# Both halves of the next head's projection in one run, ahead of the weight transposes

## The chip, the cores and the metric

The kernel runs on one core of a Trainium2 chip. The metric is the time of one execution on the device in microseconds (us), and the time before is the median of three runs. All durations below come from one profiled execution. PE is TensorE's matmul stream and PEld its weight loads, DVE is VectorE, ACT is ScalarE, POOL is GpSimd, SP is the engine that issues most transfers.

## The reference, cut to what matters

One layer of a decoder is computed for 1024 prompt tokens and 8 sample tokens. The part that the change touches is the projection to queries, keys and values and the differential attention of the prompt, eight heads of two 64-wide maps each:

```python
h = _rms_norm(x, p['g_mix'], RMS_EPS)
z = h @ p['w_in']
q = _rope(z[..., OFF_Q:OFF_K].reshape(B, T, N_HEADS, 2, HEAD_DIM), pos)
k = _rope(z[..., OFF_K:OFF_V].reshape(B, T, N_HEADS, 2, HEAD_DIM), pos)
v = z[..., OFF_V:OFF_G].reshape(B, T, N_HEADS, 2 * HEAD_DIM)
...
s = jnp.einsum('bqhcd,bkhcd->bhcqk', q, k).astype(jnp.float32) * (HEAD_DIM ** -0.5)
p = jax.nn.softmax(s, axis=-1)
a = p[:, :, 0] - lam * p[:, :, 1]
return jnp.einsum('bhqk,bkhe->bqhe', a.astype(v.dtype), v)
```

Behind the attention come the pooling branch, the gates, the output projection and the MLP, which the change leaves as they are.

## The kernel before

Each engine has a program of its own, written out by hand; engines meet through semaphores, and an engine that waits holds up everything behind it in its own program. The order of the work is the order of the code: no scheduler moves anything.

The heads are worked one behind the other. While head h is attended, head h + 1 is projected. `head` on TensorE (line 969 on, called for heads 0 to 6; the last head has a function of its own) goes through nine steps s = 0 to 8, one for each block of 128 queries and one to finish:

- `scores` (L896, with the mask L900): the scores of query block s against all keys up to it, in two maps.
- `values` (L928): the product of the weights of block s - 2 with the values; it reads the transposed weights aT, which ACT copies out of PSUM.
- `project` (L839): 128 tokens of the next head's projection, in two halves of 12 matmuls (128x384), which add up in one PSUM bank.
- `weight_transposes` (L919): the weights of block i = s - 1 are turned block by block, up to four into bank_t[0] (r = 0) and from block i = 4 on the rest, up to four, into bank_t[1] (r = 1). ACT copies both to SBUF (`weight_copy`, L1443).
- `turn_qk` (L861, L862; "the turn"): the rotated queries and keys of block t = s - 1 of the next head are transposed, also into bank_t[1] (the last of them, t = 7, into another bank). ACT and DVE take their high and low parts out (L1420, L1931).
- `out_transposes` (L936), in step 3 of heads 1 to 6: the output of the head before is transposed in two groups of four, the first into bank_t[1], before the turn; ACT copies it out (`on_out`, L1459).

The bank bank_t[1] is thus shared by the second weight group, the turn and the first output group, and the turn waits for whoever used it last. With t = 4, 5, 6 this is the weight copy of the same step (`s_atc`), in step 3 (t = 2) of heads 1 to 6 it is `on_out` of the same step (`s_one`), else it is the turn of the step before (`s_qklo`), with t = 7 a projection's bank. ACT's own order in a step is:

```python
if s < NTT:
    exps(h, s, 0)
    exps(h, s, 1)
if s >= 2:
    o_out(h, par, s - 2)
...
    weight_copy(h, s - 1, 0)
...
    weight_copy(h, s - 1, 1)
...
    o_squares(h, par, s - 2)
...
    on_out(h - 1, 0)
...
    qk_high(h + 1, 1 - par, s - 1, turn_bank(s - 1))
```

`exps` are the exponentials (L1436), `o_out` takes the values' result out (L1448), `o_squares` squares it (L1453), `qk_high` copies the turn (L1420).

Of the kernel before, what the change touches and what calls it, by code (L numbers as in the profile page):

```python
# [18 lines left out]
NTT = SEQ // P  # L19
# [80 lines left out]
def need(eng, sem, value):  # L100

    if isinstance(value, int) and value <= 0:
        return
    eng.wait_ge(sem, value)


def decoder_layer(nc, ins, outs):
# [209 lines left out]
    with ExitStack() as ctx:  # L317
# [64 lines left out]
        def rows(t):  # L382
            return P if t < NTT else DEC

        def toks(t):
            return slice(t * P, t * P + rows(t))
# [14 lines left out]
        def z_of(hp, t):  # L401

            if hp == 0 and t < NTT:
                return first_z(t)
            return ps[:, 3] if t == 1 else ps[:, 5] if t == NTT else bank_z
# [5 lines left out]
        def z_before(hp, t):  # L411

            before = {0: -1, 1: 0, 2: 1, NTT: 2}.get(t, t)
            return 9 * hp + before

        def turn_bank(t):
            return ps[:, 3] if t == NTT - 1 else bank_t[1]
# [396 lines left out]
        def _(pe):  # L814
# [12 lines left out]
            def project(hp, t, half):  # L827

                n = rows(t)
                bank = z_of(hp, t)  # L830
                if half == 0:
                    need(pe, s_zfree, z_before(hp, t) if hp else t - 1)
                    if hp and t == 1:
                        pe.wait_ge(s_qklo, 8 * hp)
                for kt in range(4 * half, 4 * half + 4):
                    if t == 0 and kt % 2 == 0:
                        pe.wait_ge(s_wlo, WQ * hp + kt // 2 + 1)
                    for m, (a, w) in enumerate(((h_hi, w_hi), (h_hi, w_lo), (h_lo, w_hi))):
                        mm = pe.matmul(bank[0:n, 0:3 * P], a[:, kt, toks(t)], w[:, :, kt, :],  # L839
                                       start=(kt == 0 and m == 0), stop=(kt == KT - 1 and m == 2))  # L840
                if half == 1:
                    mm.then_inc(s_z, 1)
                elif t == (NTT - 1 if hp else NTT):
                    mm.then_inc(s_wq, 1)
# [14 lines left out]
            def qk_transposes(hp, par, t, bank=bank_t[1]):  # L859
                pe.wait_ge(s_qk, 9 * hp + t + 1)  # L860
                pe.transpose(bank[:, 0:P], q_nat[:], ident[:])  # L861
                pe.transpose(bank[:, P:2 * P], kv_st[:, par, t, 0], ident[:]).then_inc(s_qkt, 1)  # L862

            def first_scores(h, par):

                pe.wait_ge(s_qklo, 8 * h + 2)
                need(pe, s_exp, 16 * h)
                for i in range(2):
                    o, n = first_col(h, i), (i + 1) * P
                    for m, (q, k) in enumerate(((qk_hi, qk_hi), (qk_lo, qk_hi), (qk_hi, qk_lo))):  # L870
                        for c in range(2):
                            part = slice(HD * c, HD * c + HD)
                            pe.matmul(bank_s[:, c, o:o + n], q[part, par, 0, i * P:(i + 1) * P], k[part, par, 1, 0:n],
                                      start=(i == 0 and m == 0), stop=(m == 2), skip_group_check=(i == 1))
                for i in range(2):
                    o = first_col(h, i) + i * P
                    for c in range(2):
                        pe.matmul(bank_s[:, c, o:o + P], identb[:], mask[:], start=False, stop=True,
                                  skip_group_check=True).then_inc(s_s, 1)

            def scores(h, par, i):

                pe.wait_ge(s_qklo, 8 * h + (NTT if i == (2 if h == HEADS - 1 else 4) else i + 1))
                need(pe, s_exp, 16 * h + 2 * (i - 1 if h == HEADS - 1 and 2 <= i <= 3 else i))
                if h == HEADS - 1 and i == 2:
                    pe.wait_ge(s_zl, HEADS - 1)
                if i == 4 and h < HEADS - 1:
                    pe.wait_ge(s_zfree, z_before(h + 1, NTT))
                    pe.wait_ge(s_zl, h + 1)
                diag, o = i // 4, first_col(h, i)  # L890
                for b in range(1 + diag):
                    n = min(512, (i + 1) * P - 512 * b)
                    for m, (q, k) in enumerate(((qk_hi, qk_hi), (qk_lo, qk_hi), (qk_hi, qk_lo))):
                        for c in range(2):
                            part = slice(HD * c, HD * c + HD)
                            pe.matmul(bank_s[:, c, o + 512 * b:o + 512 * b + n], q[part, par, 0, i * P:(i + 1) * P],  # L896
                                      k[part, par, 1, 512 * b:512 * b + n], start=(m == 0),
                                      stop=(m == 2))
                for c in range(2):
                    pe.matmul(bank_s[:, c, o + i * P:o + (i + 1) * P], identb[:], mask[:], start=False, stop=True,  # L900
                              skip_group_check=True).then_inc(s_s, 1)
# [21 lines left out]
            def values(h, par, i):  # L923
                pe.wait_ge(s_atc, 12 * h + ROUNDS[i + 1])
                pe.wait_ge(s_zfree, 9 * h + i + 1)
                need(pe, s_oe, 8 * h + i)
                for k in range(i + 1):
                    mm = pe.matmul(bank_o[:, 0:P], aT[:, i % 2, k * P:(k + 1) * P], kv_st[:, par, k, 1],  # L928
                                   start=(k == 0), stop=(k == i))
                mm.then_inc(s_o, 1)  # L930

            def out_transposes(h, par, r, banks):
                if r == 0:
                    pe.wait_ge(s_on, h + 1)
                for t in range(4 * r, 4 * r + 4):
                    mm = pe.transpose(banks[r][:, (t - 4 * r) * P:(t - 4 * r + 1) * P],  # L936
                                      o_st[:, par, t], ident[:])
                mm.then_inc(s_ont, 1)
# [30 lines left out]
            def head(h, par, normed):  # L969

                def turn_qk(t):

                    if t == 0:
                        need(pe, s_atc, 12 * h)
                    elif t == NTT - 1:
                        pe.wait_ge(s_zfree, z_before(h + 1, 2) + 1)
                    elif t >= 4:
                        pe.wait_ge(s_atc, 12 * h + ROUNDS[t] + 2)
                    else:
                        pe.wait_ge(s_qklo, 8 * (h + 1) + t)  # L980
                    if t == 2 and normed:
                        pe.wait_ge(s_one, 2 * h - 1)
                    qk_transposes(h + 1, 1 - par, t, turn_bank(t))

                for s in range(NTT + 1):
                    if s == 0:
                        first_scores(h, par)
                    elif 2 <= s < NTT:
                        scores(h, par, s)
                    if 2 <= s < NTT:  # L990
                        values(h, par, s - 2)
                    elif s == 0 and normed:
                        values(h - 1, 1 - par, NTT - 1)
                    if s < NTT:
                        project(h + 1, s, 0)
                    if s == NTT:
                        values(h, par, s - 2)
                    if s == 1 and not normed:
                        pe.wait_ge(s_qklo, NTT)
                    if s >= 1:  # L1000
                        weight_transposes(h, s - 1, 0, True)
                    if s >= 5:
                        weight_transposes(h, s - 1, 1, True)
                    if normed and s == 3:
                        pe.wait_ge(s_qklo, 8 * (h + 1) + 2)
                        out_transposes(h - 1, 1 - par, 0, bank_t[::-1])
                    if s < NTT:
                        project(h + 1, s, 1)
                    if s == 0 and not normed:
                        project_samples(1)  # L1010
                    if s >= 1:
                        turn_qk(s - 1)
                    if s == NTT and h + 2 < HEADS:
                        project_samples(h + 2)
                    if normed and s == 3:
                        pe.wait_ge(s_atc, 12 * h + ROUNDS[2] + 1)
                        out_transposes(h - 1, 1 - par, 1, bank_t[::-1])
# [1750 lines left out]
```

## Time and profile before

| what | us |
|---|---|
| median of 3 runs (1653.74 to 1654.89) | 1653.92 |
| the profiled execution's own time | 1654.19 |
| its span in the trace | 1652.4 |
| PE busy | 1634.4 (99%) |
| DVE busy | 1122.8 (68%) |
| ACT busy | 722.4 (44%) |

The span is what the trace covers; the time holds 1.8 us more that lie around it. Matmuls overlap in the array, so a row's duration is longer than the distance to the next row's start; what a matmul costs in a stream is that distance. Heads 0 to 6 fill about 60 to 477 us, the last head follows, and from about 545 us on come stages that the change does not touch.

### The profile page before, as it was taken

Reading aid. Unit: us, or ns where it says so; the run is one execution under the profiler, and the core shown is the slowest. Engines: PE = TensorE matmul, PEld = TensorE weight load, DVE = VectorE, ACT = ScalarE, POOL = GpSimd, SP = SyncE. Lnnn points to the kernel's source line nnn. Section 1 sums busy time; section 2 is a strip of 40 time slices with the busy share of each in tenths; the row PEclk is TensorE's granted clock in tenths of the full one; section 3 lists DMA queues with packets and bytes.
Section 4 is the critical chain, followed back from the end, with each engine's and each line's share of the span. In section 5 each row is a group of like instructions: output and inputs, shape, how many; then the busy total and the mean of one; then the engine's idle time right before and its main releaser. Section 6 shows DMA issues by size and latency. Waiting matters only on the chain.

```text
span 1652.4 us, 30770 instructions
## 1 busy us (share of the span) xinstructions
PE 1634.4 (99%) x12396; PEld 1587.4 (96%) x12396; DVE 1122.8 (68%) x1813; ACT 722.4 (44%) x1474; POOL 113.5 (7%) x180
## 2 busy tenths in 40 slices
PE   8999999999999999999999999999999999999997
PEld 7899999999989999999999999999999999999997
DVE  6666666666665888864444467776777786868685
ACT  5355554555564321554322354333433544444452
POOL 3211211221210000000000000000000000000001
PEclk9999999999999999999999999999999999999999
DMA  6202201220204557475111322444444824343323
GB/s 200 65 2 77 78 27 52 78 58 21 72 17 155 172 167 267 161 268 190 52 58 58 103 64 97 141 142 152 148 148 153 306 83 154 136 158 128 99 79 129
DMA packets 153071, 194.75 MB, mean 118 GB/s; under 512 B 7642, under 2 KB 121370, under 8 KB 150874
## 3 DMA queue, kind: packets, MB, share of 16 engines
q1 hardware_dynamic: 138352, 160.59, 30.1%
q10 hardware_dynamic: 14578, 32.20, 5.4%
q8 instruction: 99, 1.62, 0.4%
q14 instruction: 42, 0.34, 0.1%
HBM read 148.86 MB, written 44.13 MB: 117 GB/s over the span
## 4 chain that ended last, share of the span: by engine, by line
PE 97%; DVE 2%; ACT 0%; issue 0%; DMA 0%; DVEq 0%; POOL 0%; ACTq 0%; POOLq 0%
PE ps L1245 36%; PE ps L963 27%; PE ps L839 17%; PE ps L928 4%; PE ps L896 3%; PE ps L919 2%; PE ps L1298 1%; PE ps L1355 1%; PE ps L900 1%; PE ps L855 1%; PE ps L823 1%; PE ps L1061 1%; PE ps L936 0%; PE ps L861 0%; PE ps L862 0%; PE ps L1369 0%
## 5 line engine op out<-in xcount | busy, mean ns | idle before, releaser
L839 PE MATMUL ps<-w_hi,h_hi 128*128 128x384 f32 x520 | 184.5, 355 | 0.0
L839 PE MATMUL ps<-w_hi,h_lo 128*128 128x384 f32 x520 | 175.9, 338 | 0.0
L839 PE MATMUL ps<-w_lo,h_hi 128*128 128x384 f32 x520 | 175.2, 337 | 0.0
L1245 PE MATMUL ps<-d_hi,m_hi 128*128 128x258 f32 x784 | 158.7, 284 | 0.5 <-DVE x L2499 0.4
L1245 PE MATMUL ps<-d_lo,m_hi 128*128 128x258 f32 x784 | 159.2, 284 | 0.0
L1245 PE MATMUL ps<-d_hi,m_lo 128*128 128x258 f32 x784 | 158.2, 283 | 0.0
L1436 ACT ACTIVATE prob<-ps,nbias 128x256 f32<-128x256 f32 (+7 forms) x128 | 95.0, 742 | 127.7 <-DVE nbias L1942 125.3
L1245 PEld LDWEIGHTS ps<-d_hi,m_hi 128*128 128x128 f32 x784 | 121.6, 190 | 1.0 <-DVE x L2499 0.7
L1245 PEld LDWEIGHTS ps<-d_hi,m_lo 128*128 128x128 f32 x784 | 122.3, 190 | 0.0
L1245 PEld LDWEIGHTS ps<-d_lo,m_hi 128*128 128x128 f32 x784 | 121.9, 190 | 0.0
L1681 ACT ACTIVATE m_hi<-m_pair 128x512 fp32r<-128x512 f32 (+1 forms) x128 | 76.7, 600 | 102.7 <-PE ps L1245 88.6
L2332 DVE TENSOR_TENSOR m_lo<-m_pair,m_hi 128x512 fp32r<-128x512 f32 (+1 forms) x128 | 83.8, 654 | 51.1 <-ACT m_hi L1681 49.9
L1939 DVE TENSOR_REDUCE mx<-ps 128x1 f32<-128x256 f32 (+7 forms) x128 | 96.0, 750 | 20.0 <-PE ps L900 20.0
L1681 ACT ACTIVATE m_hi<-m_sum 128x512 fp32r<-128x512 f32 (+1 forms) x96 | 57.8, 602 | 109.6 <-PE ps L1245 83.7
L1245 PE MATMUL ps<-t_hi,m_hi 128*128 128x258 f32 x512 | 103.6, 284 | 0.0
L1245 PE MATMUL ps<-t_hi,m_lo 128*128 128x258 f32 x512 | 103.4, 283 | 0.0
L1245 PE MATMUL ps<-t_lo,m_hi 128*128 128x258 f32 x512 | 103.4, 283 | 0.0
L1534 ACT ACTIVATE w_hi<-w_raw 128x1024 fp32r<-128x1024 f32 x42 | 44.4, 1056 | 133.6 <-PE ps L963 117.8
L839 PEld LDWEIGHTS ps<-w_hi,h_hi 128*128 128x128 f32 x520 | 97.4, 187 | 1.1 <-DVE kv_st L1927 0.2
L963 PE MATMUL ps<-h_hi,w_hi 128*128 128x344 f32 x456 | 98.4, 324 | 0.0
L839 PEld LDWEIGHTS ps<-w_lo,h_hi 128*128 128x128 f32 x520 | 97.6, 188 | 0.6
L839 PEld LDWEIGHTS ps<-w_hi,h_lo 128*128 128x128 f32 x520 | 96.9, 186 | 0.7
(299 smaller groups left out, 4048.4 us busy)
## 6 DMA issues: line engine op xcount, KB each, us to landing
ff_combination_scratch<-ff_st SPq DMA_DIRECT2D x14, 1806.0 KB, 7.1
d_raw<-ff_combination_scratch ACTq DMA_DIRECT2D x21, 1032.0 KB, 7.3
w_raw<-in_w_in SPq DMA_DIRECT2D x41, 512.0 KB, 5.5
kv_pages<-in_cache_k SPq DMA_DIRECT2D x32, 512.0 KB, 5.2
kv_pages<-in_cache_v SPq DMA_DIRECT2D x32, 512.0 KB, 4.7
m_pair<-in_w_up SPq DMA_DIRECT2D x16, 1024.0 KB, 9.7
m_pair<-in_w_down SPq DMA_DIRECT2D x24, 512.0 KB, 5.1
out<-kv_st SPq DMA_DIRECT2D x16, 512.0 KB
```

What stands on the lines that cost most here:

```text
L823: mm = pe.transpose(first_h_bank(t, r)[:, k * n:(k + 1) * n], x_nrm[0:n, t % 2, kt * P:(kt + 1) * P], ident[0:n, 0:n])
L839: mm = pe.matmul(bank[0:n, 0:3 * P], a[:, kt, toks(t)], w[:, :, kt, :], start=(kt == 0 and m == 0), stop=(kt == KT - 1 and m == 2))
L896: pe.matmul(bank_s[:, c, o + 512 * b:o + 512 * b + n], q[part, par, 0, i * P:(i + 1) * P], k[part, par, 1, 512 * b:512 * b + n], start=(m ...
L919: mm = pe.transpose(bank_t[r][:, (k - 4 * r) * P:(k - 4 * r + 1) * P], prob[:, i % 2, 0, k * P:(k + 1) * P], ident[:])
L928: mm = pe.matmul(bank_o[:, 0:P], aT[:, i % 2, k * P:(k + 1) * P], kv_st[:, par, k, 1], start=(k == 0), stop=(k == i))
L963: mm = pe.matmul(ps[:, SET[sp] + c, 0:CH], w, a[:, c * CH:(c + 1) * CH], start=(first and m == 0), stop=(last and m == 2))
L1245: mm = pe.matmul(acc[:, c], w[:, kt], a[:, kt % kts, c * CW:(c + 1) * CW], start=(opens and kt == 0 and m == 0), stop=(kt == n - 1 and m = ...
L1436: act.activation(prob[:, i % 2, c, 0:n], bank_s[:, c, o:o + n], ACT.Exp, bias=nbias[:, i % 2, c:c + 1], scale=SCALE, accum_out=sums[:, i, ...
L1534: act.activation(w_hi[:, lp], w_raw[:, lp], ACT.Copy).then_inc(s_whi, 1)
L1681: act.activation(weight_place(k)[0], weight_source(k), ACT.Copy).then_inc(s_mhi, 1)
L1939: dve.tensor_reduce(mx[:, i % 2, c:c + 1], bank_s[:, c, o:o + n], AX_X, ALU.max).then_inc(s_mx, 1)
L2332: dve.tensor_tensor(lo, weight_source(k), hi.bitcast(F32), ALU.subtract).then_inc(s_mlo, 1)
```

## The change

In steps 1 to 7 of heads 0 to 6 the second half of the projection moves ahead, directly behind the first half; the weight transposes, in step 3 the first output transposes, and the turn come behind it. In steps 0 and 8 nothing moves. No instruction is added or removed and no wait is changed.

```diff
@@ -993,6 +993,7 @@
                         values(h - 1, 1 - par, NTT - 1)
                     if s < NTT:
                         project(h + 1, s, 0)
+                        project(h + 1, s, 1)
                     if s == NTT:
                         values(h, par, s - 2)
                     if s == 1 and not normed:
@@ -1004,8 +1005,6 @@
                     if normed and s == 3:
                         pe.wait_ge(s_qklo, 8 * (h + 1) + 2)
                         out_transposes(h - 1, 1 - par, 0, bank_t[::-1])
-                    if s < NTT:
-                        project(h + 1, s, 1)
                     if s == 0 and not normed:
                         project_samples(1)
                     if s >= 1:
```

TensorE's program in step 5 of a head, before; prob are the weights to be transposed, q_nat and kv_st the rotated queries and keys of the turn, wT_copied is the semaphore of ACT's weight copies:

```order
L919 MATMUL ps<-ident,prob 128x128 [waits wT_copied,weights_ready]
L919 MATMUL ps<-ident,prob 128x128 x3
L919 MATMUL ps<-ident,prob 128x128 [waits qk_lo_ready]
L839 MATMUL ps<-w_hi,h_hi 128x384
...
L839 MATMUL ps<-w_hi,h_lo 128x384
L861 MATMUL ps<-ident,q_nat 128x128 [waits qk_rotated,wT_copied]
L862 MATMUL ps<-ident,kv_st 128x128
```

The same place in the changed program:

```order
L839 MATMUL ps<-w_hi,h_lo 128x384
L919 MATMUL ps<-ident,prob 128x128 [waits wT_copied,weights_ready]
L919 MATMUL ps<-ident,prob 128x128 x3
L919 MATMUL ps<-ident,prob 128x128 [waits qk_lo_ready]
L861 MATMUL ps<-ident,q_nat 128x128 [waits qk_rotated,wT_copied]
L862 MATMUL ps<-ident,kv_st 128x128
```

The twelve matmuls that stood between the last weight transpose and the turn stand ahead of the first weight transpose now. Steps 6 and 7 read alike, with one and two transposes more.

TensorE's program in step 3 of heads 1 to 6, before; o_st is the output of the head before, onT_out the semaphore of ACT's `on_out`:

```order
L919 MATMUL ps<-ident,prob 128x128 x2
L936 MATMUL ps<-ident,o_st 128x128 [waits o_normed,qk_lo_ready]
L936 MATMUL ps<-ident,o_st 128x128 x3
L839 MATMUL ps<-w_hi,h_hi 128x384
...
L839 MATMUL ps<-w_hi,h_lo 128x384
L861 MATMUL ps<-ident,q_nat 128x128 [waits qk_rotated,onT_out,qk_lo_ready]
L862 MATMUL ps<-ident,kv_st 128x128
```

And in the changed program:

```order
L919 MATMUL ps<-ident,prob 128x128 x2
L936 MATMUL ps<-ident,o_st 128x128 [waits o_normed,qk_lo_ready]
L936 MATMUL ps<-ident,o_st 128x128 x3
L861 MATMUL ps<-ident,q_nat 128x128 [waits qk_rotated,onT_out,qk_lo_ready]
L862 MATMUL ps<-ident,kv_st 128x128
```

Here the turn follows the first output transposes directly.

## Rows read from the trace of the kernel before

**Rows 1.** The page: span, and busy time by engine.

```profile
span 1652.4 us, 30770 instructions
...
PE 1634.4 (99%) x12396; PEld 1587.4 (96%) x12396; DVE 1122.8 (68%) x1813; ACT 722.4 (44%) x1474; POOL 113.5 (7%) x180
```

**Rows 2.** PE's list of waits: us in total, times, longest.

```profile
PE ps L936 <- ACT aT L1443: 1.5, 1, 1.5
```

**Rows 3.** Windows, head 4 and a late stretch: length, busy by engine, clock, DMA.

```profile
299.76:359.40 59.64, 59.64 (x480) 55.61 (x478) 39.21 (x98) 30.86 (x86) 12.39 (x20) 1.00 0.19 54
487.00:491.00 4.00, 3.45 (x29) 2.81 (x28) 2.87 (x7) 2.52 (x7) 0.00 (x0) 1.00 0.00 0
```

**Rows 4.** Timeline of PE, head 3, step 7: start, duration, operation, count.

```profile
284.39 0.50 PE L896 MATMUL ps<-qk_hi 64*128 64x512 f32 x2
...
287.42 0.42 PE L839 MATMUL ps<-w_hi,h_hi 128*128 128x384 f32 x1
...
289.60 0.93 PE L919 MATMUL ps<-ident,prob 128*128 128x128 f32 x7
...
292.47 0.27 PE L861 MATMUL ps<-ident,q_nat 128*128 128x128 f32 x1
```

**Rows 5.** Timeline of PE, head 3, step 8.

```profile
294.25 1.04 PE L919 MATMUL ps<-ident,prob 128*128 128x128 f32 x8
295.13 0.27 PE L861 MATMUL ps<-ident,q_nat 128*128 128x128 f32 x1
```

**Rows 6.** Timeline of PE and ACT, head 3, steps 4 to 7; brackets: idle before.

```profile
266.29 0.60 PE L919 MATMUL ps<-ident,prob 128*128 128x128 f32 x4
266.92 0.60 ACT L1443 ACTIVATE aT<-ps 128x512 f32<-128x512 f32 x1 [0.23 <-PE ps L919]
...
274.20 0.77 ACT L1443 ACTIVATE aT<-ps 128x512 f32<-128x512 f32 x2
...
281.98 0.87 ACT L1443 ACTIVATE aT<-ps 128x512 f32<-128x512 f32 x2
...
290.12 0.36 ACT L1448 ACTIVATE o_st<-ps,rsum 128x128 f32<-128x128 f32 x1
290.38 0.98 ACT L1443 ACTIVATE aT<-ps 128x512 f32<-128x512 f32 x2
```

**Rows 7.** Timeline of PE and ACT, head 3, step 3.

```profile
258.53 0.49 PE L919 MATMUL ps<-ident,prob 128*128 128x128 f32 x3
...
259.06 0.49 ACT L1443 ACTIVATE aT<-ps 128x384 f32<-128x384 f32 x1 [0.24 <-PE ps L919]
259.45 0.30 ACT L1453 ACTIVATE junk<-o_st 128x128 f32<-128x128 f32 x1
...
259.74 0.68 ACT L1459 ACTIVATE oT_st<-ps,cols 128x512 f32<-128x512 f32 x1
```

**Rows 8.** Timeline, last head: two waits of PE for ACT.

```profile
489.57 0.46 ACT L1547 ACTIVATE up<-ps 128x344 f32<-128x344 f32 x1 [1.39 <-PE ps L1061]
490.08 0.42 PE L1061 MATMUL ps<-h_hi,w_hi 128*128 128x344 f32 x1 [0.55 <-ACT up L1547]
...
503.35 0.19 ACT L1436 ACTIVATION_READ_ACCUMULATOR prob<-ps,nbias 128x1 f32 x1
503.69 0.50 PE L896 MATMUL ps<-qk_hi 64*128 64x512 f32 x2 [0.62 <-ACT prob L1436]
```

**Rows 9.** Timeline of PE, head 3, steps 0 and 1.

```profile
240.16 0.42 PE L839 MATMUL ps<-w_hi,h_hi 128*128 128x384 f32 x1
...
246.56 0.27 PE L919 MATMUL ps<-ident,prob 128*128 128x128 f32 x1
...
248.76 0.27 PE L861 MATMUL ps<-ident,q_nat 128*128 128x128 f32 x1
...
249.92 0.44 PE L928 MATMUL ps<-kv_st,aT 128*128 128x128 f32 x2
```

**Rows 10.** Timeline of ACT, head 3, step 1.

```profile
247.15 0.27 ACT L1443 ACTIVATE aT<-ps 128x128 f32<-128x128 f32 x1
```

## The prediction

> **What bounds the kernel now.** The page comes first: PE is busy for 1634.4 of 1652.4 us and no engine beside TensorE for more than 68% of the span [rows 1]. The next view is the list of what PE waited for, because a change of order on PE can win back only what stands there, and can lose whatever it uncovers. The list has eight rows for the whole span, none of them in heads 0 to 6; the longest in the attention, in the last head, is 1.5 us [rows 2]. The third view is the window of one head: from 299.76 to 359.40 PE is busy for 59.64 of 59.64 us at a granted clock of 1.00 [rows 3]. So heads 0 to 6 are a closed stream of matmuls. There is no idle time to recover, and each new wait of PE goes to the end of the kernel in full, since PE is just as full behind the heads.
>
> **What the change moves.** In 49 steps (seven heads, steps 1 to 7) twelve matmuls leave the place between the weight transposes and the turn. They were two things there: work, which is only moved, and a cover of about 2.2 us for ACT, which empties the bank that the turn needs next. The sum has these parts.
>
> **The work itself: nothing.** A run of 36 projection matmuls takes 246.56 - 240.16 = 6.40 us [rows 9], a run of 12 takes 289.60 - 287.42 = 2.18 us [rows 4]; the difference is 0.176 us for each matmul, and one run of 24 takes 2.18 + 12 x 0.176 = 4.29 us. Transposes one behind the other cost (295.13 - 294.25) / 8 = 0.11 us each [rows 5]. Step 7 from the projection to the turn took 292.47 - 287.42 = 5.05 us [rows 4]; in the new order it is 4.29 + 7 x 0.11 = 5.06 us without waits. So I put the run that is saved at zero. The bound on the side of a gain is what each run pays over its matmuls, 2.18 - 12 x 0.176 = 0.07 us, 49 times: 3.4 us.
>
> **Steps 5, 6 and 7: the turn waits for two weight copies.** It writes the bank that the second copy reads. Counted from the first of the weight transposes: ACT's first copy begins 266.92 - 266.29 = 0.63 us later when ACT is free, as its bracket says that it was [rows 6]. The two copies of these steps take 0.77, 0.87 and 0.98 us together, back to back [rows 6], so they end at 1.40, 1.50 and 1.61 us. From an end on ACT to the matmul that waits for it, two rows differ: 490.08 - (489.57 + 0.46) = 0.05 us and 503.69 - (503.35 + 0.19) = 0.15 us [rows 8]; I take the middle, 0.10. Without a wait the turn could start behind its 5, 6 or 7 transposes, at 0.55, 0.66 and 0.77 us. PE then loses 0.95, 0.94 and 0.94 us, together 2.83 us in a head and 2.83 x 7 = 19.8 us in heads 0 to 6. Before, the twelve matmuls covered this entirely.
>
> ACT is free for the first copy in the new order, too. In step 7 it finished the exponentials and the values' result at 290.12 + 0.36, which is 6.1 us behind the start of the scores at 284.39 [rows 4, 6]; the transposes used to begin 5.2 us behind that start and held the copy up, and begin (287.42 - 284.39) + 4.29 = 7.3 us behind it now.
>
> **Step 3 of heads 1 to 6: the turn waits for the output copy.** ACT's order there is weight copy, squares, output copy. From the first weight transpose the copy begins at 259.06 - 258.53 = 0.53 us, the squares at 0.92, the output copy at 259.74 - 258.53 = 1.21, and it lasts 0.68 us [rows 7]: its end is at 1.89, PE goes on at 1.99. The turn would be ready behind three weight and four output transposes, at 7 x 0.11 = 0.77 us. The loss is 1.22 us, six times: 7.3 us.
>
> **What else loses its cover, at no cost.** The values of the next step read the same weight copy. Their shortest cover is in step 1: one transpose, then turn and scores, 249.92 - 248.76 = 1.16 us [rows 9], so 1.27 us behind the transpose; a one-block copy begins no later than the 0.53 us of step 3, lasts 0.27 us [rows 10], and with 0.10 us is through at 0.90. In steps 5 to 7 the turn has waited for both copies already. The bank of the projection is freed earlier than before, because the projection ends earlier. The last weights of step 8 need DVE's low part of step 7's turn, and have the values between (294.25 - 292.47 = 1.78 us from the turn on [rows 4, 5]), as before.
>
> **The sum.** 19.8 + 7.3 + 0 = 27.1 us. On the profiled execution's own 1654.19 us this gives 1681.3; it lies 0.27 us above the median of 1653.92, and on the median the sum gives 1681.0, which I forecast. Bounds: with 0.05 us for each release and the 3.4 us of saved runs the loss is 27.1 - 27 x 0.05 - 3.4 = 22.3; with 0.15 us, and in each of the 27 waits a refill of the array as long as one more transpose (0.11 us), it is 27.1 + 1.35 + 3.0 = 31.4. That is 1676 to 1685; I widen it a little, to 1675 to 1687, for ACT work that comes between in a head I did not read.
>
> **The rivals.**
> Smaller loss: only one of the two kinds of waits appears. With step 3 alone it is 1653.9 + 7.3 = 1661 us, with steps 5 to 7 alone 1674. For it speaks only that neither wait has a record in the trace of before; against it, that the waiting matmuls and their semaphores are unchanged and the releasing ACT work lies beside the transposes in the rows. 5 in 100.
>
> Larger loss: a second wait follows in the same steps, most likely the values behind the shorter cover. If they lacked 0.3 us in each of the 49 steps, 14.7 us come on top: 1696 us. The 0.37 us of slack worked out for step 1 speaks against it. 8 in 100.
>
> The clock falls: in the last head PE waited for 1.5 us [rows 2], and the stretch behind that wait still shows a granted clock of 1.00 [rows 3], the level of 2.4 GHz. Against that stands that the change makes 27 such gaps, three of them in neighbouring steps. If the run of 24 behind each gap went at 1.2 GHz, it would take 4.29 us more, 27 times: 116 us, and 1797 us in all. 2 in 100, because the one stretch that I can read went the other way. The Trainium skill, page "TensorE: Matmul & The Clock Gate", section "A second HAM failure mode: psum-queue depth-cycling", describes such a case: a kernel in which PE pauses shortly between groups of matmuls, while PSUM banks cycle, was seen to swing between the two clock levels. By that rule the change would cost the clock too; the trace so far does not agree.
>
> No difference: ACT empties the bank in time. It would take a release within 0.55 to 0.77 us, and the first copy alone begins at 0.63 us. 1654 us, 2 in 100.
>
> Faster: the saving of 0.07 us for each run that is merged is real and the waits do not come, 1653.9 - 3.4 = 1650.5 us. It decides from the point at which the 27 waits together stay under 3.4 us, 0.13 us each; their start lies at 0.95. 1 in 100.
>
> **How the numbers follow.** 82 in 100 stay for the forecast and its range; a measurement of this kernel can tell about 0.2%, 3.3 us, from no change. Slower by more than that holds the forecast, both other losses and the clock: 0.97; within it 0.02; faster 0.01. The range leaves out the rivals, 18 in 100.
>
> **What would show it.** In the profile of the changed kernel, PE's list of waits should have two new rows: the turn (L861) for ACT's weight copy (L1443), 21 times and about 0.9 us each as lost time, and the turn for ACT's output copy (L1459), six times and about 1.2 us. The idle time in the list can read 0.1 to 0.2 us less for each, since a matmul's row is longer than its share of the stream. A window over one of heads 1 to 6 should be about 59.6 + 2.83 + 1.22 = 63.7 us long, head 0 2.8 us longer than before, and everything behind head 6 as long as before. Projection runs should read 24 matmuls in 4.3 us. Waits that are shorter than 0.5 us would show the start of the copies wrong; values (L928) or scores (L896) in the list, the cover; a clock below 1.00, the clock. A head that is no longer than 59.6 us would make the whole prediction wrong.

## The result, and the profile after

The changed kernel takes 1682.8 us (median of 4 runs, 1682.21 to 1684.5) against 1653.83 us of the kernel before on the same chip: a ratio of 1.0172, 95% interval 1.0159 to 1.0184, so 26 to 30 us slower. The forecast was 1681.0 us, in a range of 1675 to 1687.

The page of the changed kernel, span and busy time, to be read against [rows 1]:

```profile
span 1681.4 us, 30770 instructions
...
PE 1641.3 (98%) x12396; PEld 1589.5 (95%) x12396; DVE 1126.0 (67%) x1813; ACT 722.9 (43%) x1474; POOL 113.7 (7%) x180
```

The instructions are the same in number, DVE and ACT have the same work. The span is 29.0 us longer and PE is busy for only 6.9 us of it: a matmul's row is longer than its share of the stream [rows 5], so a part of each wait lies under the rows beside it.

PE's list of waits (us in total, times, longest) has two rows more than before, together 21.9 us:

```profile
PE ps L861 <- ACT aT L1442: 15.6, 21, 0.7
PE ps L861 <- issue: 6.3, 6, 1.1
```

L861 is the turn, L1442 the weight copy (one line up from L1443 of before). The six waits that are put down to "issue" are those of step 3; the trace names no releaser for them. The window of one head, from the start of its first projection to that of the next:

```profile
188.66:252.46 63.80, 60.51 (x479) 55.79 (x478) 39.58 (x98) 30.97 (x86) 12.38 (x20) 1.00 0.17 51
```

The head is 63.80 us long where one took 59.60, at the same clock of 1.00. (The window of [rows 3] is 59.64 us long, but it ends 0.04 us behind the start of the next head's projection, which is at 359.36.) The timeline of the changed kernel (start, duration, operation, count, idle before) shows both places in one head, step 3 above and step 7 below:

```profile
209.16 0.49 PE L919 MATMUL ps<-ident,prob 128*128 128x128 f32 x3
209.49 0.60 PE L936 MATMUL ps<-ident,o_st 128*128 128x128 f32 x4
...
209.69 0.49 ACT L1442 ACTIVATE aT<-ps 128x384 f32<-128x384 f32 x1 [2.31 <-PE ps L919]
...
210.37 0.68 ACT L1458 ACTIVATE oT_st<-ps,cols 128x512 f32<-128x512 f32 x1
...
211.15 0.30 PE L861 MATMUL ps<-ident,q_nat 128*128 128x128 f32 x1 [1.06 <-issue]
211.28 0.27 PE L862 MATMUL ps<-ident,kv_st 128*128 128x128 f32 x1
...
239.15 0.42 PE L839 MATMUL ps<-w_hi,h_hi 128*128 128x384 f32 x1
...
243.45 0.93 PE L919 MATMUL ps<-ident,prob 128*128 128x128 f32 x7
...
244.08 0.98 ACT L1442 ACTIVATE aT<-ps 128x512 f32<-128x512 f32 x2 [1.87 <-PE ps L919]
...
245.12 0.33 PE L861 MATMUL ps<-ident,q_nat 128*128 128x128 f32 x1 [0.74 <-ACT aT L1442]
245.28 0.27 PE L862 MATMUL ps<-ident,kv_st 128*128 128x128 f32 x1
245.39 1.73 PE L928 MATMUL ps<-kv_st,aT 128*128 128x128 f32 x14
```

In step 7 the copies end at 244.08 + 0.98 = 245.06 and the turn starts at 245.12, 0.06 us later. In step 3 the output copy ends at 210.37 + 0.68 = 211.05 and the turn starts at 211.15. Both times ACT had been idle for about 2 us before its first copy, so PE waits for the length of ACT's work and not for ACT's turn to come. The projection's 24 matmuls fill 243.45 - 239.15 = 4.30 us.

### The profile page after: what moved, and what is told of

Read it like the earlier page. It is cut to its first block, busy times and chain, and to the rows that moved or that the text cites. A ratio compares the mean times of both kernels' runs of the same rounds, so it can differ in the third digit from the quotient of the medians.

```text
span 1681.4 us, 30770 instructions
## 1 busy us (share of the span) xinstructions
PE 1641.3 (98%) x12396; PEld 1589.5 (95%) x12396; DVE 1126.0 (67%) x1813; ACT 722.9 (43%) x1474; POOL 113.7 (7%) x180
## 4 chain that ended last, share of the span: by engine, by line
PE 96%; DVE 2%; issue 1%; ACT 1%; DMA 0%; DVEq 0%; POOL 0%; ACTq 0%; POOLq 0%
PE ps L1244 36%; PE ps L963 26%; PE ps L839 16%; PE ps L928 4%; PE ps L896 3%; PE ps L919 2%; PE ps L1297 1%; PE ps L1354 1%; PE ps L861 1%; PE ps L900 1%; PE ps L855 1%; PE ps L823 1%; ACT aT L1442 1%; PE ps L1060 1%; PE ps L936 0%
## 5 line engine op out<-in xcount | busy, mean ns | idle before, releaser
L839 PE MATMUL ps<-w_hi,h_hi 128*128 128x384 f32 x520 | 180.6, 347 | 0.0
L1938 DVE TENSOR_REDUCE mx<-ps 128x1 f32<-128x256 f32 (+7 forms) x128 | 96.0, 750 | 21.9 <-PE ps L900 21.9
```

The costliest lines, as they stand in the source:

```text
L1938: dve.tensor_reduce(mx[:, i % 2, c:c + 1], bank_s[:, c, o:o + n], AX_X, ALU.max).then_inc(s_mx, 1)
```

## The experiments

Two theories were set against each other. A, lost cover: nothing is dearer in the new order, but in steps 3, 5, 6 and 7 the turn stands directly behind work that fills its bank, and PE waits while ACT empties it. B, the order itself costs, alike in each of the 49 merged steps. A third, C, is that a merged run is cheaper by 0.07 us and the waits hide it. Medians of the kernel before lay between 1653.8 and 1655.1 us on the chips used; the ratios below are to its runs on the same chip, and differences in us are worked out from them. All kernels compute everything.

**Undoing the change in step 3, in steps 5 to 7, and in both.** The edit, with the condition `normed and s == 3`, `s >= 5`, or either:

```diff
                         project(h + 1, s, 0)
-                        project(h + 1, s, 1)
+                    if s < NTT and not (s >= 5 or normed and s == 3):
+                        project(h + 1, s, 1)
...
+                    if s < NTT and (s >= 5 or normed and s == 3):
+                        project(h + 1, s, 1)
                     if s == 0 and not normed:
                         project_samples(1)
```

> The changed order, but in step 3 of heads 1 to 6 the second half of the projection stands between the first output transposes and the turn again. A, lost cover (the turn waits for ACT's copies in steps 3, 5, 6 and 7 alone): step 3 gives its 6 x 1.28 us back, 1682.8 - 7.7 = 1675.1 us, the row of PE waiting at the turn six times for 1.1 us is gone and the one with 21 waits stays. B, every merged step costs the same, about 29.0 / 49 = 0.59 us: 43 steps stay merged, 1653.8 + 43 x 0.59 = 1679.2 us.

Measured: 1675.18 us, ratio 1.0122 (1.0107 to 1.0138). PE's list of waits has one of the two rows:

```profile
PE ps L861 <- ACT aT L1445: 15.6, 21, 0.7
```

> The changed order, but in steps 5, 6 and 7 the second half stands between the weight transposes and the turn again. A, lost cover: only step 3's waits are left, 1653.8 + 7.7 = 1661.5 us, six waits of 1.1 us in PE's list and none of the 21. B, the same cost in each merged step: 28 of 49 stay, 1653.8 + 28 x 0.59 = 1670.3 us.

Measured: 1662.61 us, ratio 1.0045 (1.0030 to 1.0060), and the other row is left:

```profile
PE ps L861 <- issue: 6.3, 6, 1.1
```

> Both places split as before; only steps 1, 2 and 4, and step 3 of head 0, keep the merged run (22 of 49). A, lost cover: nothing waits in these steps, 1653.8 us. B, the same cost in each merged step: 1653.8 + 22 x 0.59 = 1666.8 us. C, a merged run saves 0.07 us, which the waits hid: 1653.8 - 22 x 0.07 = 1652.3 us.

Measured: 1655.07 us, ratio 1.0001 (0.9992 to 1.0010), no row at the turn. All three times fall on A. The two places add up: 7.4 us are left when steps 5 to 7 are undone and 20 us when step 3 is, together 27.6. B would have needed 13 us in the third kernel. C's 1.5 us lie just at the edge of the interval, so this run alone does not exclude them; the lengths of single steps, below under "The work itself", do.

**The same order, without the shared bank.** If A holds, the full order must cost nothing once the turn need not wait. The turns of steps 3, 5, 6 and 7 were put into free columns of the values' bank, with the waits that this needs:

```diff
         def turn_bank(t):
+            if t == 2 or 4 <= t <= 6:
+                return ps[:, 7, P:]
             return ps[:, 3] if t == NTT - 1 else bank_t[1]
...
+                if h < HEADS - 1 and (i == 2 or 4 <= i <= 6):
+                    pe.wait_ge(s_qklo, 8 * (h + 1) + i + 1)
...
-                    elif t >= 4:
-                        pe.wait_ge(s_atc, 12 * h + ROUNDS[t] + 2)
...
-                    if t == 2 and normed:
+                    if t == 2 or 4 <= t <= 6:
+                        pe.wait_ge(s_oe, 8 * h + t)
+                    if t == 3 and normed:
                         pe.wait_ge(s_one, 2 * h - 1)
```

(The first added wait is that of the values for the turn in their bank. The second weight transposes wait for the copy of the block before, as well.)

> The full order of the change, but the turns of steps 3, 5, 6 and 7 go into the free columns of the values' bank, so that they need not wait for ACT's copies; values and second weight transposes get the waits that this makes necessary. A, lost cover: the waits at the turn go with the shared bank, though the order of the change is complete, 1653.8 us, within 1 us. B, the order itself costs: 1682.8 us as with the change. C, the saving of 49 merged runs becomes visible: 1653.8 - 3.4 = 1650.4 us.

Measured: 1671.87 us, ratio 1.0105 (1.0090 to 1.0121), 17.4 us slower, which neither theory had. The turn's rows are gone from the list of waits, and a new one stands there, for the values (L934 here):

```profile
PE ps L934 <- DVE qk_lo L1936: 11.4, 7, 1.6
```

The timeline of this kernel shows it once in a head, at the end of step 7:

```profile
237.65 0.27 PE L863 MATMUL ps<-ident,q_nat 128*128 128x128 f32 x1
237.76 0.27 PE L864 MATMUL ps<-ident,kv_st 128*128 128x128 f32 x1
...
239.10 0.42 DVE L1936 TENSOR_TENSOR qk_lo<-ps,qk_hi 128x256 fp32r<-128x256 f32 x1 [1.06 <-ACT qk_hi L1425]
...
239.67 0.57 PE L934 MATMUL ps<-kv_st,aT 128*128 128x128 f32 x3 [1.64 <-DVE qk_lo L1936]
```

The turn starts as soon as the transposes are through. But step 8 has no scores, so the values follow the turn directly and now wait for their own bank until DVE has taken out the turn's low part, which waits for ACT in its turn. The wait that I took away came back as one that I had added. From the projection of step 7 to that of the next head the trace has 14.21 us where it had 12.34 before; these 1.87 us are most of the 2.26 that a head is longer. The second form puts the turn of step 7 into a bank of the scores that is free there (the turn waits for the exponentials that read this bank, and the next head's first scores for the turn):

```diff
-            if t == 2 or 4 <= t <= 6:
+            if t in (2, 4, 5):
                 return ps[:, 7, P:]
-            return ps[:, 3] if t == NTT - 1 else bank_t[1]
+            return ps[:, 4] if t == 6 else ps[:, 3] if t == NTT - 1 else bank_t[1]
```

> As the first kernel with other banks (turns of steps 3, 5 and 6 in the values' bank), but the turn of step 7 goes into a bank of the scores, which is free there, so that the values right behind it, in step 8, need not wait for it. A, lost cover, with the 11.4 us of the first form put down to my own wait of those values: 1653.8 us, and about 1.2 us more where the values of step 6 still waited 0.17 us seven times: 1655 us. B, what was left in the first form belongs to the changed order: 1671 us again. C, the saving of 49 merged runs: 1650.4 us, or 1651.6 with the 1.2 us.

Measured: 1664.47 us, ratio 1.0057 (1.0043 to 1.0070): 9 us are left. The list of waits names a part of them:

```profile
PE ps L934 <- ACT aT L1450: 3.7, 7, 0.5
```

and the timeline shows the same place again:

```profile
237.05 0.98 ACT L1450 ACTIVATE aT<-ps 128x512 f32<-128x512 f32 x2 [1.88 <-PE ps L923]
...
237.29 0.27 PE L864 MATMUL ps<-ident,kv_st 128*128 128x128 f32 x1
...
238.08 0.60 PE L934 MATMUL ps<-kv_st,aT 128*128 128x128 f32 x3 [0.52 <-ACT aT L1450]
```

The values of step 8 read the weight copy, which ends at 237.05 + 0.98 = 238.03. The same stretch from step 7 on takes 13.13 us here, 0.79 us more than before, which is 5.5 us in seven heads; the rest is what the third form keeps. In the changed kernel the turn's wait had covered this one. So in step 7 no other bank helps: the twelve matmuls are needed there for the values as well. The third form splits the projection in step 7, as before, and keeps the other bank for steps 3, 5 and 6.

> 42 of the 49 steps keep the merged order; the turns of steps 3, 5 and 6 go into the values' bank, and step 7, where no free bank without a new wait was found, has its projection split as before. All as differences to the kernel before on the same chip. A, lost cover: no wait is left but 0.17 us in step 6, seven times, so 1 to 2 us slower. B, the order itself costs in each merged step: 42 x 0.59 = 25 us slower. C, a merged run saves 0.07 us: 2.9 us less than A, so 1 to 2 us faster.

Measured: 1658.25 us, ratio 1.0020 (1.0011 to 1.0029), 3.3 us slower (1.8 to 4.8). No wait of a turn or of values is in the list; a head takes 59.99 us from scores to scores (179.23 to 239.22 in the trace) where it took 59.60. With 42 of 49 steps in the merged order B's 25 us are out.

The forecast of A was 1 to 2 us, a little low. From the start of one step's projection to that of the next the trace shows where the rest lies: the stretch from step 3 takes 7.89 us where it took 7.73, the one from step 5 7.96 for 7.75, and those from steps 2, 4 and 6 differ by 0.03 us at most. The two longer ones hold waits too short for the list of PE (the first two rows are step 3, the others the values of step 6):

```profile
203.14 0.49 ACT L1453 ACTIVATE aT<-ps 128x384 f32<-128x384 f32 x1 [2.31 <-PE ps L923]
203.68 0.42 PEld L942 LDWEIGHTS ps<-ident,o_st 128*128 128x128 f32 x4 [0.16 <-ACT aT L1453]
...
219.78 0.42 DVE L1941 TENSOR_TENSOR qk_lo<-ps,qk_hi 128x256 fp32r<-128x256 f32 x1 [0.84 <-ACT qk_hi L1430]
220.35 1.35 PE L934 MATMUL ps<-kv_st,aT 128*128 128x128 f32 x10
```

In step 3 the second output transposes, which go into bank_t[0], start 0.05 us behind the end of the weight copy that reads this bank (203.63): one more copy that the twelve matmuls had covered, and that the expectation had left out. In step 6 the values start 0.15 us behind DVE's part of the turn (220.20), the wait that was added. The two stretches make 6 x 0.16 + 7 x 0.21 = 2.4 of the 3.3 us. So most of the excess is waits again, and not the order.

**Doses of cover.** Six, or three, of the moved matmuls go back between the transposes and the turn:

```diff
-                        project(h + 1, s, 1)
+                        project(h + 1, s, 1, 0, 4 if s == 0 else 2)
...
+                    if 1 <= s < NTT:
+                        project(h + 1, s, 1, 2, 4)
```

(The two last arguments say from where to where the quarters of the second half are made, three matmuls each; with three behind it is 3 for 2.)

> The changed order with six of the 24 projection matmuls put back between the transposes and the turn in steps 1 to 7: a cover of 6 x 0.176 = 1.06 us. A, lost cover, a wait that a cover shortens us for us: the loss of 0.97 to 1.01 us in steps 5 to 7 is covered, of the 1.28 us in step 3 some 0.2 us stay, six times: 1655.0 us. B, the cost goes with the number of matmuls that were moved: half of the 29 us stay, 1668.3 us.

Measured: 1658.0 us, ratio 1.0016 (1.0007 to 1.0026), 2.6 us slower (1.2 to 4.3), where A said 1.2 and B 14.5; no row at the turn. Of this the stretch from step 3 holds 0.21 us in each of six heads (7.94 us for 7.73), the 0.2 us that six matmuls do not cover there.

> The same with three matmuls put back, a cover of 0.53 us. A, lost cover: 0.44 to 0.48 us stay in steps 5 to 7, 21 times, and 0.75 us in step 3, six times: 9.7 + 4.5 = 14.2 us, 1668.0 us. B, by the number of matmuls moved, three quarters of 29 us stay: 1675.6 us.

Measured: 1668.79 us, ratio 1.0086 (1.0070 to 1.0101), 14.2 us slower (11.6 to 16.7), as A said; B's three quarters would be 21.8 us. Both rows are back in the list of waits, shorter:

```profile
PE ps L861 <- ACT aT L1444: 4.5, 21, 0.2
...
PE ps L861 <- issue: 3.2, 6, 0.5
```

The loss is not in proportion to what is moved, as B would have it; it follows what the cover lacks.

**ACT's order in step 3.** The output copy is made before the squares:

```diff
+                    if normed and s == 3:
+                        on_out(h - 1, 0)
                     if s >= 2:
                         o_squares(h, par, s - 2)
...
-                    if normed and s == 3:
-                        on_out(h - 1, 0)
```

> The changed kernel, but ACT copies the first output transposes in step 3 before it squares the values' result, not after. A, lost cover (the turn of step 3 waits for the end of that copy): the copy can begin when the transposes are through, about 1.0 us behind the first weight transpose where it began at 1.21, so each of six waits shrinks by about 0.2 us: the row of 6.3 us falls to about 5.0 us, and the time to 1681.5 us, which the time itself can hardly tell. Rival: the wait of step 3 has another end, the row stays at 6.3 us.

Measured: 1681.0 us, ratio 1.0159 (1.0143 to 1.0174), which can't be told from the change. The list of waits can:

```profile
PE ps L861 <- ACT aT L1442: 15.6, 21, 0.7
PE ps L861 <- issue: 5.0, 6, 0.8
```

The row of step 3 falls from 6.3 to 5.0 us and the other stays, so the waits without a named releaser do end with ACT's output copy.

**The suspected cost made longer.** In steps 5 to 7 ACT makes the first weight copy twice, in the new order and in the old one:

```diff
+                if r == 0 and 4 <= i <= 6 and h < HEADS - 1:
+                    act.activation(aT[:, i % 2, 0:n], bank_t[0][:, 0:n], ACT.Copy).then_inc(s_twice, 1)
+                    act.wait_ge(s_twice, 3 * h + i - 3)
                 act.activation(aT[:, i % 2, 512 * r:512 * r + n], bank_t[r][:, 0:n], ACT.Copy).then_inc(s_atc, 1)
```

> The changed kernel with ACT's first weight copy in steps 5 to 7 of heads 0 to 6 made twice, one behind the other (the suspected cost made longer by about 0.65 us, 21 times). A, lost cover: each of the 21 waits grows by that, 13.7 us on top of the change, about 42.5 us slower than the kernel before; the row of 15.6 us rises to about 29 us. B, the order itself costs: no more than the change, 29 us slower.

Measured: 1696.25 us, ratio 1.0245 (1.0230 to 1.0261), 40.5 us slower than before. The list of waits:

```profile
PE ps L861 <- ACT aT L1445: 28.8, 21, 1.4
PE ps L861 <- issue: 6.3, 6, 1.1
```

> The kernel before, with the same copies made twice. A, lost cover: the twelve matmuls behind the transposes last about 2.2 us and hide the longer copies too (in step 7 the second copy would end near 292.0, and the turn began at 292.47): no difference to the kernel before, within 1 us, no new row of waits. Rival: ACT is nearer to the end than it looks, and its longer step delays exponentials or turns: up to 13.7 us slower.

Measured: 1655.97 us, ratio 1.0004 (0.9995 to 1.0013), no new row. In the new order the row of 21 waits grows by 28.8 - 15.6 = 13.2 us, 0.63 for each wait, where the extra copy was put at about 0.65; a head is 65.69 - 63.80 = 1.89 us longer than with the change alone. The same extra work on ACT costs its full length in the new order and nothing in the old one.

## Why the prediction was right

**The bound.** A closed PE stream passes each wait on in full: two new rows of waits, and nothing won back behind head 6. From the first scores of the last head to the end the profiled runs take 1652.4 - 474.24 = 1178.2 us before and 1681.4 - 503.34 = 1178.1 us after.

**The work itself.** It was put at zero, with up to 3.4 us for a gain. The run of 24 takes 4.30 us (4.29 worked out). What merging does by itself stands in the steps that have no wait. The projections of steps 2, 3, 4 and 5 start, in one head of the kernel before:

```profile
190.52 0.42 PE L839 MATMUL ps<-w_hi,h_hi 128*128 128x384 f32 x1
196.75 0.42 PE L839 MATMUL ps<-w_hi,h_hi 128*128 128x384 f32 x1
...
204.48 0.43 PE L839 MATMUL ps<-w_hi,h_hi 128*128 128x384 f32 x1
211.79 0.42 PE L839 MATMUL ps<-w_hi,h_hi 128*128 128x384 f32 x1
```

and of the changed kernel:

```profile
198.62 0.42 PE L839 MATMUL ps<-w_hi,h_hi 128*128 128x384 f32 x1
204.87 0.42 PE L839 MATMUL ps<-w_hi,h_hi 128*128 128x384 f32 x1
...
213.86 0.42 PE L839 MATMUL ps<-w_hi,h_hi 128*128 128x384 f32 x1
221.13 0.42 PE L839 MATMUL ps<-w_hi,h_hi 128*128 128x384 f32 x1
```

From its projection to the next one step 2 takes 6.23 us before and 6.25 after, step 4 7.31 and 7.27. B would add 0.59 us to each and C would take 0.07 from each; the two together are 0.02 us shorter. So zero was right for the order, and a gain is out as well.

**Steps 5 to 7.** From the first weight transpose to the turn 245.12 - 243.45 = 1.67 us were measured in step 7, and 1.71 worked out. The release was 0.06 us, near the lower of the two bounds. The loss up to the next work is a little larger, though: from the projection to the values step 7 takes 245.39 - 239.15 = 6.24 us, where it took 292.69 - 287.42 = 5.27. That is 0.97 us against the 0.94 of the sum, since the first transpose behind a wait takes longer (0.16 us for 0.11). So the sum came this close by two small errors that cancel: its release was 0.04 us too long, and only its upper bound had a term for the first transpose. ACT was free for the first copy, as forecast (idle for 1.87 us before it); but in the kernel before the copy of step 7 came 290.38 - 289.60 = 0.78 us behind the first transpose with no idle time of ACT [rows 4, 6], so ACT's own work held it up there, and not the transposes, as the prediction says.

**Step 3.** The turn was put at 1.99 us behind the first weight transpose; it came at 211.15 - 209.16 = 1.99. Up to the next work, the second output transposes, the step takes 211.39 - 204.87 = 6.52 us from its projection on, where it took 261.59 - 256.35 = 5.24: 1.28 us against 1.22.

**The sum.** A head grew by 63.80 - 59.60 = 4.20 us, forecast 4.05. From the first scores of head 0 to those of the last head the profiled runs take 474.24 - 59.56 = 414.68 us before and 503.34 - 60.41 = 442.93 after: the change costs 28.25 us there, against 27.1 of the sum. The medians differ by 29.0, and their interval (26 to 30) holds both. The other 0.85 us between the two profiles lie ahead of head 0's attention, where the change moves nothing. The first wait for a load explains 0.1 us of them (2.2 and 2.4 in the lists of waits). The first projection starts at 13.16 us before and at 13.54 after; its matmuls start some 0.32 us apart until 14.28 and until 15.94, and 0.17 from there on. Why they do so longer in one run stays open.

**The rivals.** The smaller loss needed one of the waits to be absent, and both are there. The larger loss named the values: they do not wait in the changed kernel, but the second kernel with other banks showed that in step 8 their wait stands right behind that of the turn, with 0.5 us. The granted clock is 1.00 from the first scores of head 0 to those of the last head, with all 27 gaps in between, and the run of 24 behind a gap took the 4.30 us given above. The swing between two clock levels that the Trainium skill tells of for pauses between groups of matmuls ("TensorE: Matmul & The Clock Gate", section "A second HAM failure mode: psum-queue depth-cycling") did not happen here, at 27 gaps of about 1 us.

## What to carry to other kernels

Independent work between a producer and the next user of the same PSUM bank is cover, even where the profile shows no wait at all; before moving it, add up the length of the copies that it hides, from the first transpose to the release. Here PE's stream was closed, and merging runs of one kind won nothing. How much cover is needed can be found by doses: six of twelve matmuls left 2.6 us of 29, three left 14. Taking one wait away by another buffer can uncover the next one behind it, so look at who follows the freed instruction.

## What was not expected of the hardware

The first transpose behind a wait took longer than one in a stream: from its start to the next one's 245.28 - 245.12 = 0.16 us in step 7 and 211.28 - 211.15 = 0.13 us in step 3, against 0.11 us [rows 5]. Together with the release (0.06 and 0.10 us from the end of ACT's row) this is nearly all that a wait cost beyond ACT's own work: 0.95 of 0.97 us in step 7 and 1.24 of 1.28 in step 3 are accounted for.
